# A token tile run ahead of its neighbour in the last output column of every stage

**Profiler page.** The page is one execution under the profiler, slowest core; times in us unless marked ns, Lnnn a source line. Parts: engine busy times, 40 slices in busy tenths (PEclk is TensorE's granted clock), DMA queues, the critical chain, the costliest instruction groups (busy, mean ns, idle before and its releaser), DMA issues.

```text
span 3239.5 us, 47396 instructions
## 1 busy us (share of the span) xinstructions
PE 3189.8 (98%) x20092; PEld 2852.8 (88%) x20092; DVE 2035.9 (63%) x2889; ACT 1415.4 (44%) x2128; POOL 837.1 (26%) x377
## 2 busy tenths in 40 slices
PE   8999999999999999999999999999999999999998
PEld 7887999988779999889998889999899988889997
DVE  6577755445857444476666637667667566466756
ACT  5354544443635444354443324444445333244542
POOL 1210033320500333202321430232123223312322
PEclk9999999999999999999999999999999999999999
DMA  5211223322203332323322322332323223222322
GB/s 175 82 40 53 97 98 118 104 98 68 70 27 107 102 112 94 125 67 105 130 80 83 123 92 74 106 129 79 105 95 116 96 91 117 78 91 98 125 84 78
DMA packets 223219, 308.95 MB, mean 95 GB/s; under 512 B 7872, under 2 KB 151248, under 8 KB 222752
## 3 DMA queue, kind: packets, MB, share of 16 engines
q1 hardware_dynamic: 219424, 291.41, 27.0%
q0 software_dynamic: 3584, 14.52, 1.3%
HBM read 303.80 MB, written 2.10 MB: 94 GB/s over the span
## 4 chain that ended last, share of the span: by engine, by line
PE 69%; DVE 21%; ACT 6%; issue 3%; DMA 1%; POOL 0%; DVEq 0%; SPq 0%; ACTq 0%
PE bank L609 21%; PE bank L611 21%; PE bank L610 21%; DVE wlo L2141 5%; ACT whi L1349 4%; DVE wraw L2163 2%; DVE raw_w L2163 2%; PE bank L629 1%; DVE ul_w L2351 1%; PE bank L1007 1%; DVE zt L2346 1%; DVE wkk_o L2983 1%; DMA wraw<-in_e_w_in 1%; DVE t_w L2346 1%; DVE gb L2981 1%
## 5 line engine op out<-in xcount | busy, mean ns | idle before, releaser
L3226 POOL TENSOR_TENSOR wlo<-wraw,whi 128x1024 fp32r<-128x1024 f32 (+1 forms) x189 | 492.5, 2610 | 1310.9 <-ACT whi L1349 1310.8
L609 PE MATMUL bank<-xh,whi 128*128 128x256 f32 (+1 forms) x2456 | 719.0, 293 | 15.3 <-DVE xl L2443 7.9
L610 PE MATMUL bank<-xl,whi 128*128 128x256 f32 (+1 forms) x2456 | 713.6, 291 | 0.0
L611 PE MATMUL bank<-xh,wlo 128*128 128x256 f32 (+1 forms) x2456 | 713.5, 291 | 0.0
L1349 ACT ACTIVATE whi<-wraw 128x1024 fp32r<-128x1024 f32 (+2 forms) x399 | 435.0, 1095 | 628.6 <-PE bank L611 478.8
L3226 POOL TENSOR_TENSOR wlo<-raw_w,whi 128x1024 fp32r<-128x1024 f32 x114 | 292.5, 2570 | 839.7 <-ACT whi L1349 839.7
L609 PEld LDWEIGHTS bank<-xh,whi 128*128 128x128 f32 x2456 | 464.0, 189 | 33.8 <-DVE wlo L2141 10.3
L2141 DVE TENSOR_TENSOR wlo<-wraw,whi 128x1024 fp32r<-128x1024 f32 (+1 forms) x210 | 278.0, 1327 | 314.9 <-ACT whi L1349 314.1
L609 PE MATMUL bank<-whi,uh_w 128*128 128x512 f32 x1216 | 474.3, 390 | 0.7 <-DVE ul_w L2772 0.7
L611 PE MATMUL bank<-whi,ul_w 128*128 128x512 f32 x1216 | 473.4, 389 | 0.0
L610 PE MATMUL bank<-wlo,uh_w 128*128 128x512 f32 x1216 | 473.3, 389 | 0.0
(11 more groups left out here) (402 smaller groups left out, 4966.9 us busy)
## 6 DMA issues: line engine op xcount, KB each, us to landing
wraw<-in_w_in SPq DMA_DIRECT2D x26, 1024.0 KB, 5.1
wraw<-in_ffn_w_gate SPq DMA_DIRECT2D x40, 512.0 KB, 4.7
raw_w<-in_ffn_w_gate SPq DMA_DIRECT2D x40, 512.0 KB, 4.6
raw_w<-in_ffn_w_up SPq DMA_DIRECT2D x40, 512.0 KB, 4.7
wraw<-in_ffn_w_up SPq DMA_DIRECT2D x40, 512.0 KB, 4.7
wraw<-in_ffn_w_down SPq DMA_DIRECT2D x20, 1024.0 KB, 5.0
raw_w<-in_ffn_w_down SPq DMA_DIRECT2D x20, 1024.0 KB, 5.0
raw_w<-in_mlp_w SPq DMA_DIRECT2D x19, 1024.0 KB, 5.0
```

The lines of the kernel that those rows point to most:

```text
L609: M.matmul(o, lh, rh, start=start, stop=False, skip_group_check=more)
L610: M.matmul(o, lh, rl, start=False, stop=False, skip_group_check=more)
L611: return M.matmul(o, ll, rh, start=False, stop=stop, skip_group_check=more)
L3226: G.tensor_tensor(lo[:, 0:n], raw[:, 0:n], hi[:, 0:n].bitcast(F), ALU.subtract).then_inc(*k.w_lo.inc(("lo", j)))
```

**Old kernel.**

- median of 3 runs: 3241.26 us (3240.82 to 3241.34)
- span of the profiled execution: 3239.5 us
- TensorE matmuls busy: 3189.8 us (98%)
- VectorE busy: 2035.9 us (63%)
- ScalarE busy: 1415.4 us (44%)
- GpSimd busy: 837.1 us (26%)
- chain that ended last: PE 69%, DVE 21%, ACT 6%, issue 3%, DMA 1%

**Reference program.**

```python
# first block, per layer
h = _layer_norm(DN_ALPHA * h + mixer(h), ln1_g[i], ln1_b[i])        # mixer ends in @ w_out
u = jnp.square(jax.nn.relu(h @ mlp_w1[i])) @ mlp_w2[i]
h = _layer_norm(DN_ALPHA * h + u, ln2_g[i], ln2_b[i])
h = h + jax.nn.sigmoid(h @ ple_gate_w[i]) * (p[i] @ ple_w[i])
...
# second block, per layer
x = x + 0.5 * _swiglu(_rmsnorm(x, ffn1_norm), w_gate, w_up, w_down)
x = x + mixers(_rmsnorm(x, mix_norm) @ w_in) @ w_out
x = x + 0.5 * _swiglu(_rmsnorm(x, ffn2_norm), w_gate, w_up, w_down)
...
return _rmsnorm(x, final_norm)
```

**Change tried.** In the last column of every stage that ends this way, TensorE runs tiles 0 and 1 over all parts, then tile 2 alone over all parts, then tile 3 part by part, with the turns of tiles 0 and 1 after the same part numbers as before, now of tile 3. ScalarE and VectorE take tile 2's bank (update, statistics, and what hangs on them) ahead of the loop over the parts, in which they do the turns and the weight splits. The number of matmuls and of all other instructions is the same.

```diff
@@ tensor_program, tm
             if early and c + 512 >= c1:
                 parts = k_items(nk)
-                for tts in ((0, 1), (2, 3)):
+                for tts in ((0, 1), (2,), (3,)):
                     for p, kr in enumerate(parts):
-                        j = slots.get(tag, 0 if tts[0] else p)
+                        j = slots.get(tag, 0 if tts[-1] == 3 else p)
                         for tt in tts:
                             if p == 0:
                                 take(key[tt], True)
...
-                        if tts[0]:
+                        if tts[-1] == 3:
                             slots.done()
                             if p == turn_after:
                                 ho.finish(1)
@@ scalar_program, tm
                 then((*name, c, 0), c, 0)
                 then((*name, c, 1), c, 1)
+                then((*name, c, 2), c, 2)
                 parts = -(-nk // 2)
                 for part in range(parts - 1):
                     slots.done()
...
                     slots.prepare()
+                slots.done()
                 if tag in ("e_out", "o_out"):
-                    slots.done()
                     slots.prepare()
-                    then((*name, c, 2), c, 2)
-                else:
-                    then((*name, c, 2), c, 2)
-                    slots.done()
                 then((*name, c, 3), c, 3)
```

**After the run.** Slower: a run takes 1.0% more time than it did.

The changed kernel takes 3273.62 us (median; 3272.92 to 3277.97) against 3241.1 us (3240.82 to 3241.34) of the kernel before in the same comparison: 1.0105 times, with a 95% interval of 1.0092 to 1.0117. The profiled execution of the changed kernel spans 3271.9 us, 32.4 us more than before.

What follows compares the result with a forecast made beforehand. TensorE, busy 98% of the span, was taken as the bound, losing time by stage-boundary waits: 12.5 + 6.6 + 8 = 27 us, plus a little for slower matmuls, some given back; predicted 3269 us, range 3250 to 3286.

Steps and rivals of the forecast that it cites:

- Slower by 28 us, range 3250 to 3286: Whole kernel: predicted 3269 us, slower by 28 us; chance 0.86 of being slower by over 0.2%.
- The sum of 27 us: Stalls at the stage boundaries: 12.5 us at five RMS norms, 6.6 at two LayerNorms, 8 at four others.
- After tile 2's end the chain to turn 1's low copy takes 10.1 us, TensorE has 7.6 us of work, so it stalls 2.5 us: Five RMS norm boundaries after a GLU or mixer: TensorE's next first product waits 2.5 us each for turn 1.
- What moves is the order on VectorE and ScalarE: Last column: its length stays, but tile 2's update and statistics now stand ahead of turned tiles and weight splits.
- a reason why the time might fall: During tile 3, VectorE catches up because late-released splits cost less, giving about 3236 us; chance 0.07 of over 0.2% faster.
- The turns fall after later parts of tile 3: TensorE's last column: turns of tiles 0 and 1 come after later parts of tile 3; no separate size given.
- About 3.3 us at two LayerNorm boundaries, 2 us at the four around the second MLP product and the gate: LayerNorm: tile 2 costs VectorE 1 us more; the other four wait only for weights or a later turn.
- Plus a little for slower matmuls after each stall: TensorE after each boundary stall: matmuls run slower, adding a little to the 27 us; no size given.
- At most 4.9 us of the turns' waits and half a microsecond at the end are given back: Turns of tiles 2 and 3 regain at most 3.0 + 1.9 us, the end about half a microsecond; partly already counted.

**Why the time came out slower, and what of the prediction held.**

**The outcome and its cause.** The change makes the kernel 32.5 us slower (3241.1 to 3273.6 us) because the turned tiles and the next stage's first weight parts reach the next stage's first product too late. TensorE, busy for 98% of the span, now waits 24.4 us for low copies of turned tiles, where it waited for none at such a boundary before. In the profiled executions some 24 us of the loss are waits, and 8.7 us are TensorE's own busy time, matmuls that ran at a lower granted clock behind some of these waits. Two things push the copies back.

The larger is TensorE's own new order. With tile 3 running last over all parts, the weight slots of the last column come free three, two, one and no tile parts before the column's end instead of six, four, two and none. ScalarE, which takes its work in program order, can't write the next high part until then, and the first copy of a turned tile stands behind it. With nothing changed but the moment at which the slots are declared free, the kernel took 3262.1 us, 20.8 us more than the kernel before. TensorE's new order also makes its transposes later. The two don't add up: with both of them, and the old order on ScalarE and VectorE, the kernel took 3259.7 us, and with the transposes put back in that kernel 3262.1 us. In the first of these the copy waited for the late transpose, in the second for the high part. So either of the two seems enough for most of this loss; late transposes alone were not run.

The second is that ScalarE and VectorE take tile 2's bank first. Between the kernel with only TensorE's order changed and the whole change lie the remaining 14 us. In the profiled executions the difference is 13.0 us, and 7.6 of them are TensorE's busy time (3190.9 to 3198.5 us), so over half of this part is the lower clock behind the longer waits. The two parts overlap and are no independent terms: with tile 2 first, the splits would queue behind it even if their slots were free early. That second part alone wasn't run, and could not be: under TensorE's old order its transpose of tile 1 would wait for a scaling that stands behind tile 2's update, and tile 2's last matmuls come after that transpose.

**"Slower by 28 us, range 3250 to 3286": held.** The measured loss is 32.5 us. The sum of 27 us was more than the waits brought (24 us), and the slower matmuls, "a little" in the prediction, made up for that and more; that the two errors have opposite signs is luck.

**"After tile 2's end the chain to turn 1's low copy takes 10.1 us, TensorE has 7.6 us of work, so it stalls 2.5 us": held.** The terms of the chain add up to 10.2 us. At the first GLU's end the chain took 9.7 us and the wait was 2.63 us; at the other four boundaries of the kind (an RMS norm behind a GLU or a mixer) it was 2.61 to 2.63 us. When ScalarE's first high split was moved ahead of tile 2's root (the small instruction on ScalarE that its norm needs), the wait fell by 0.95 us to 1.68 us, and VectorE's idle time before the first copy fell by as much. That these queues keep their order is what the Trainium skill, "PSUM — Partial Sum Buffer", section "Engine vs sequencer instructions", says of ScalarE, VectorE and GpSimd (their queues "are strict FIFO"); by that rule work put ahead holds up all behind it, and the trace agrees: at the first GLU's end the last matmul with the old piece in that split's slot started at 1766.49, and tile 0's transposes at 1768.08, yet the split started only at 1768.97, right behind the root that waited for tile 2's statistics.

**"What moves is the order on VectorE and ScalarE": wrong as the account of the cause.** It named tile 2's update and statistics as what delays the copies and gave the slots' later release no term of its own; the late release appears only as a reason why the time might fall. Putting the old order back on ScalarE and VectorE returned 14 of 32.5 us and left 18.4. The step that failed is the high split that the sum puts between tile 2's root and the first copy, as a cost that only tile 2's work pushes there. In the kernel before, that split started at 1748.53, ahead of the transposes at 1749.88, and cost nothing. With only the slots freed late it started at 1760.48, behind the transposes at 1757.97, and held the copy up although tile 2's work stood where it used to. The stall of 2.5 us came out because the sum is that of the changed order, in which root and split both stand ahead of the copy; it could not tell which part of the stall the order of the two engines brings.

**"The turns fall after later parts of tile 3": true, and without cost in the changed kernel.** With the turns put back to their old moments it took 3272.6 us, and the wait stayed at 2.64 us. Where ScalarE and VectorE kept their old order, the late turn was what the first copy waited for, as said above, so there it is not shown to be free.

**"About 3.3 us at two LayerNorm boundaries, 2 us at the four around the second MLP product and the gate": the first was too small, the second right only in sum.** The waits for the low copy at the two were 3.71 us each, and with slower matmuls behind them the boundaries cost 4.4 and 4.5 us. The four cost 2.9, 3.0, 0.8 and 0.8 us, 7.5 together against 8. At the ends of the second MLP product TensorE waits for a low weight part, as forecast (2.78 us each); behind the second gate it waits 3.32 us for a low copy, which takes the place of two waits of 1.92 and 1.04 us in the kernel before.

**"Plus a little for slower matmuls after each stall": mis-sized.** TensorE's busy time grew by 8.7 us, more than the gap of 5.5 us between the sum of 27 us and the measured 32.5. The following view shows stretches of the changed kernel (us, busy time of TensorE matmuls, weight loads, VectorE, ScalarE and GpSimd, then the granted clock, DMA share and GB/s), the 48 matmuls from the end of a wait to the next turn. The first is at the first GLU's end, after a wait of 2.63 us, the second at a mixer's end, after 2.61 us:

```profile
1775.30:1782.70 7.40, 7.32 (x49) 7.35 (x50) 6.69 (x10) 1.24 (x2) 0.00 (x0) 0.77 0.41 143
1996.30:2002.20 5.90, 5.83 (x48) 5.86 (x49) 5.40 (x9) 1.85 (x4) 0.00 (x0) 1.00 0.30 89
```

The same matmuls take 1.5 us more where the clock falls. The GLU boundaries cost 4.0 to 4.1 us for that reason and the mixers' 2.6 us, where the prediction had 2.5 for each. Eight boundaries show such a lower mean in the stretch, 0.76 to 0.80, which by these 1.5 us would be some 12 us (an estimate); the kernel before has such stretches too, in other places, so that the busy time grew by less.

**"At most 4.9 us of the turns' waits and half a microsecond at the end are given back": held in size.** The waits for a scaled tile fell from 4.9 to 0.6 us, and the end gained 0.4 us: tile 2 is updated before tile 3's last matmul. The prediction reads both waits as the turns of tiles 2 and 3, but the 1.9 us were the turn of tile 1 behind the second gate, at 1403.32.

**What to carry to other kernels.**

When a loop over weight parts is split so that one tile runs last alone, look at when each part's buffer comes free, not only at when each tile is done: here finishing tile 2 three tile parts earlier kept three of four weight slots longer, and that alone cost 20.8 us. On an engine that runs in order, work is early only if what stands ahead of it is free to run; before moving a bank's update ahead, count what lies behind it (here the copies that the next product needs) against the time that TensorE's remaining work gives. A wait of 2.6 us on a TensorE that is otherwise always busy cost 4 us at three boundaries here and 2.6 us at two.

**What was not expected of the hardware.**

Two waits of nearly the same length, followed by the same 48 matmuls, ended differently. In the changed kernel, microsecond by microsecond at the first GLU's end, after the wait of 2.63 us:

```profile
1773.00:1775.30 2.30, 0.00 (x0) 0.00 (x0) 2.30 (x4) 0.84 (x1) 0.00 (x0) 1.00 0.04 4
1775.30:1776.30 1.00, 0.92 (x8) 0.95 (x9) 1.00 (x1) 0.00 (x0) 0.00 (x0) 1.00 0.65 133
1776.30:1777.30 1.00, 1.00 (x9) 1.00 (x8) 0.96 (x4) 0.00 (x0) 0.00 (x0) 0.77 1.05 403
1777.30:1778.30 1.00, 1.00 (x7) 1.00 (x6) 1.00 (x1) 0.00 (x0) 0.00 (x0) 0.50 1.04 406
1778.30:1779.30 1.00, 1.00 (x7) 1.00 (x7) 0.93 (x4) 0.00 (x0) 0.00 (x0) 0.50 0.32 113
1779.30:1780.30 1.00, 1.00 (x7) 1.00 (x6) 0.60 (x3) 0.75 (x2) 0.00 (x0) 0.52 0.00 0
1780.30:1782.70 2.40, 2.40 (x23) 2.40 (x22) 2.19 (x2) 0.49 (x1) 0.00 (x0) 1.00 0.00 0
```

The granted clock was still 1.00 (2.4 GHz) during the wait and in the first microsecond of work, fell to 0.50 (1.2 GHz) only after TensorE was busy again, and came back some 3.3 us later. At the mixers' ends it stayed at 1.00 throughout. The Trainium skill, "TensorE: Matmul & The Clock Gate", Part 1, has two levels of the gate, full and half rate, set by how busy the engine has been recently; the trace agrees on the two levels, with the 0.50 and 1.00 above. What decides between the two cases was not settled here. Nor is the length of the wait alone a guide: in the kernel before, the 4.0 us after a wait of 1.92 us at the second gate's end (1403.3 to 1407.3) had a granted clock of 0.57, and one and the same wait of 2.54 us during attention was followed by 0.75 before and by 1.00 after the change. In the kernels with waits of 1.4 to 1.7 us at the ends of the GLUs and mixers the clock behind them stayed at 1.00, which is why their boundaries cost hardly more than their waits.
